# Moving every large on-chip buffer of a three-layer fp32 block kernel to a multiple of 2048 bytes

## The edit

`base` is rounded up to 2048 (it becomes 18432). Eight small buffers of 1856 bytes together go into the gap between the first free byte and `base`; the other eight go to the end of the memory, and `k.limit` comes down by their `TAIL`. The lower group moves up by 1920 bytes, the upper group down by 1856 (`x` goes to 139264), so that the large buffers of both begin at a multiple of 2048. The distance between the groups shrinks by 3776 bytes; distances within a group stay. No instruction, wait, size or transfer is added or removed.

```diff
+TAIL = 32 * -(-VEC_COLS // 8) + 6 * DC * 8 + 2 * (2 * DC * 4) + 4 * 32
...
-        base = -(-nc.sbuf_base // 64) * 64
+        base = -(-nc.sbuf_base // 2048) * 2048
...
-        at = 0
+        at = -(-nc.sbuf_base // 64) * 64 - base
...
-            at += -(-size // 64) * 64
+            at += -(-size // 32) * 32
...
+        k.ones = bump("ones", [P, P])
+        k.ident = bump("ident", [P, P])
+        k.pair_ones = bump("pair_ones", [P, P])
+        k.c_in = bump("c_in", [P, DC, 2])
+        k.c32 = bump("c32", [P, DC, 2])
+        k.c4 = bump("c4", [P, DC, 2, 2], F32R)
+        k.gain2 = bump("gain2", [P, DC])
+        k.shift2 = bump("shift2", [P, DC])
+        assert at <= 0
+        at = 0
...
-        k.ones = bump("ones", [P, P])
-        k.ident = bump("ident", [P, P])
-        k.eps_col = bump("eps_col", [P, 1])
-        k.vecs = bump("vecs_sb", [P, VEC_COLS])
...
-        k.shift2 = bump("shift2", [P, DC])
...
+        k.limit = at = (nc.sbuf_usable_end - base - TAIL) // 32 * 32
+        k.eps_col = bump("eps_col", [P, 1])
+        k.vecs = bump("vecs_sb", [P, VEC_COLS])
...
-        k.limit = nc.sbuf_usable_end - base
```

More of the change, by code:

```diff
@@ L4841, in build @@
         k.top = at
+        k.limit = at = (nc.sbuf_usable_end - base - TAIL) // 32 * 32
+        k.eps_col = bump("eps_col", [P, 1])
+        k.vecs = bump("vecs_sb", [P, VEC_COLS])
+        k.eps2_col = bump("eps2_col", [P, 1])
+        k.tick = bump("tick", [P, 1])
+        k.pick = bump("pick", [P, 2])
+        k.mod = bump("mod", [P, 6 * DC, 2])
+        k.gain1 = bump("gain1", [P, 2, DC])
+        k.shift1 = bump("shift1", [P, 2, DC])
+        assert at <= nc.sbuf_usable_end - base
         k.sq0, k.h320 = k.sq, k.h32
-        k.limit = nc.sbuf_usable_end - base
         k.arena = arena
```

## What the kernel has to compute

```python
def swiglu(x, w_gu, w_d):
    gate, up = jnp.split(x @ w_gu, 2, axis=-1)
    return (jax.nn.silu(gate) * up) @ w_d
...
x = x + 0.5 * rms_norm_2(swiglu(rms_norm_2(x, g[0]), ffn_wgu[i, 0], ffn_wd[i, 0]), g[1])
...
x = x + rms_norm_2(mix, g[3])
x = x + 0.5 * rms_norm_2(swiglu(rms_norm_2(x, g[4]), ffn_wgu[i, 1], ffn_wd[i, 1]), g[5])
```

## The kernel as it stood

| product | moving | stationary |
|---|---|---|
| 11, 12 | halves of `h_hi_buf`/`h_lo_buf` | `whi`/`wlo` |
| s1, s4 | halves of `h_hi_buf`/`h_lo_buf` | `sum_hi`/`sum_lo` |
| s2 | `mix_hi`/`mix_lo` | `sum_hi`/`sum_lo` |
| s3, 22 | `mix_hi`/`mix_lo` | `whi`/`wlo` |

### Profiler output for the unedited kernel

The page is one execution under the profiler, slowest core; times in us unless marked ns, Lnnn a source line. Parts: engine busy times, 40 slices in busy tenths (PEclk is TensorE's granted clock), DMA queues, the critical chain, the costliest instruction groups (busy, mean ns, idle before and its releaser), DMA issues.

```text
span 3101.5 us, 49298 instructions
## 1 busy us (share of the span) xinstructions
PE 3016.2 (97%) x19037; PEld 2555.3 (82%) x19037; DVE 2130.9 (69%) x3065; ACT 1528.4 (49%) x2263; POOL 65.0 (2%) x115
## 2 busy tenths in 40 slices
PE   7999999899999999998999999999999999999997
PEld 3888887688779898667878989789988787778996
DVE  5576666899878586775468857786764443588685
ACT  4454645677745354563245535454443332455452
POOL 1000000000000000300000000000000000000000
PEclk9999999899999999999999999999999999999999
DMA  5222222799823332110023232233232222223221
GB/s 226 89 75 76 80 81 83 268 373 379 336 68 109 109 107 89 62 62 19 17 68 102 107 104 102 84 114 109 102 103 82 76 85 78 80 76 123 102 102 68
DMA packets 97101, 354.81 MB, mean 114 GB/s; under 512 B 10896, under 2 KB 11280, under 8 KB 96528
## 3 DMA queue, kind: packets, MB, share of 16 engines
q1 hardware_dynamic: 92448, 334.54, 30.5%
q0 software_dynamic: 3168, 11.54, 1.0%
q10 hardware_dynamic: 1296, 6.11, 0.5%
HBM read 344.27 MB, written 7.86 MB: 114 GB/s over the span
## 4 chain that ended last, share of the span: by engine, by line
PE 89%; DVE 5%; ACT 4%; issue 1%; DMA 1%; POOL 0%; SPq 0%; ACTq 0%; DVEq 0%; POOLq 0%
PE bank L353 13%; PE bank L355 13%; PE bank L354 13%; PE bank L961 7%; PE bank L963 7%; PE bank L962 7%; PE bank L2812 2%; PE bank L2814 2%; PE bank L2813 2%; PE bank L557 2%; PE bank L558 1%; PE bank L562 1%; PE cbank L379 1%; PE bank L3969 1%; PE gbank L1646 1%
## 5 line engine op out<-in xcount | busy, mean ns | idle before, releaser
L325 ACT ACTIVATE whi<-raw 128x1024 fp32r<-128x1024 f32 x310 | 319.3, 1051 | 219.1 <-PE bank L355 182.3
L344 DVE TENSOR_TENSOR wlo<-raw,whi 128x1024 fp32r<-128x1024 f32 x310 | 375.6, 1222 | 70.3 <-ACT whi L325 69.3
L353 PE MATMUL bank<-h_hi_buf,whi 128*128 128x512 f32 x1008 | 410.1, 407 | 8.1 <-DVE h_lo_buf L493 5.1
L355 PE MATMUL bank<-h_hi_buf,wlo 128*128 128x512 f32 x1008 | 394.6, 391 | 0.0
L354 PE MATMUL bank<-h_lo_buf,whi 128*128 128x512 f32 x1008 | 394.2, 391 | 0.0
L353 PE MATMUL bank<-a_hi_buf,whi 128*128 128x512 f32 x832 | 324.9, 390 | 0.5 <-DVE wlo L344 0.5
L354 PE MATMUL bank<-a_lo_buf,whi 128*128 128x512 f32 x832 | 323.7, 389 | 0.0
L355 PE MATMUL bank<-a_hi_buf,wlo 128*128 128x512 f32 x832 | 323.7, 389 | 0.0
L353 PEld LDWEIGHTS bank<-h_hi_buf,whi 128*128 128x128 f32 x1008 | 190.1, 189 | 54.6 <-DVE h_lo_buf L493 6.8
L355 PEld LDWEIGHTS bank<-h_hi_buf,wlo 128*128 128x128 f32 x1008 | 190.0, 188 | 41.3
L354 PEld LDWEIGHTS bank<-h_lo_buf,whi 128*128 128x128 f32 x1008 | 190.4, 189 | 40.2 <-issue 4.1
(11 more groups left out here) (724 smaller groups left out, 7229.1 us busy)
## 6 DMA issues: line engine op xcount, KB each, us to landing
raw<-in_w SPq DMA_DIRECT2D x622, 512.0 KB, 4.0
held<-in_w SPq DMA_DIRECT2D x12, 512.0 KB, 16.5
x<-in_x ACTq DMA_DIRECT2D x2, 2048.0 KB, 11.2
sorted_y<-ysb POOLq DMA_DIRECT2D x6, 512.0 KB, 7.6
token_rows<-hrow POOLq DMA_DIRECT2D x4, 512.0 KB, 4.2
out<-x SPq DMA_DIRECT2D x8, 256.0 KB, 2.0
xc<-in_xc ACTq DMA_DIRECT2D x1, 1024.0 KB, 8.7
sorted_y<-zrow POOLq DMA_DIRECT2D x1, 512.0 KB, 3.1
```

What stands on the lines that cost most here:

```text
L325: act.activation(weights(k, g)[0], k.raw[:, g.slot, :], ACT.Copy).then_inc(k.split_hi, 2 * RING + 1 if first == COND_GROUPS * RING else 1)
L344: dve.tensor_tensor(lo, k.raw[:, g.slot, :], hi.bitcast(F32), ALU.subtract).then_inc(k.split_lo, 2 * RING + 1 if first == COND_GROUPS * RI ...
L353: pe.matmul(out, w_hi, hi, start=(t == 0), stop=False)
L355: return pe.matmul(out, w_lo, hi, start=False, stop=(t == tiles - 1))
```

## A guess before measuring

TensorE, busy 97%, was taken to bound the kernel by how quickly it starts matmuls, set by operand distance. +13.4 - 2.0 - 1.0 = +10.4 us gave 3111 us; own range 3106 to 3116, 8 in 10 3099 to 3117.

## On the chip

The kernel needs nearly the same time, 0.3% more.

The changed kernel takes 3112.14 us (median of 6 runs, 3107.96 to 3115.90), the kernel before 3102.21 us in the 6 runs beside it. The ratio is 1.003, with a 95% interval of 1.0018 to 1.0041: slower by 5.6 to 12.7 us, and by 9.9 on the medians. The forecast was +10.4 us, 3111 us.

A forecast was written before the change was run, and what follows sets the result against it.

The forecast's parts named there:

- The 256-column products: Line 961's seven-product segments: each pair goes from 9.87 to 10.08 us, over 64 pairs +13.4 us.
- s2's 1.44 as the price of all seven: Prices every product of a pair at that of `mix` moving, `sum` stationary, both in one group: 7 x 1.44 = 10.08 us.
- letting 11 rise as well: Product of `h` moving, `whi` stationary: 1.42 rises to 1.44 us, its quicker start coming from the product ahead.
- The rule that spoke against it: Skill text: TensorE reads moving operand and weights through independent ports, so no distance could matter and the sum would be 0.
- The experts: 512-column matmuls of slots 4 to 7: 504 go from 233.3 towards 226.7 ns, taken as -2.0 us, between 0 and 3.4.
- The context's projections: 192 pairs of a 512- and a 256-column matmul (`hc`, `whi`): 352 to 346.7 ns each, -1.0 us.
- 226.7 + 120.0: Context pair priced as 346.7 ns from the 512- and 256-column paces with both operands in one group.
- The ring: 512-column blocks of `h`, `a`, `whi`, `wlo`: all move by 1920 bytes together, distances and 226.7 ns stay, 0.
- VectorE, ScalarE, DMA, waits: Split times do not depend on offset; transfers keep size and order; hand-written waits stay: 0 each.
- No change: Rival: an operand's region matters, not its offset, so nothing moves; 3101 us, plus or minus 2; chance 0.23.
- Faster: Rival: starts at multiples of 2048 remove collisions, all 256-column products run at 1.36 us; -22 us, 3079 or below; chance 0.07.
- much slower: Rival: the ring's 512-column matmuls go from 226.7 to 233.3 ns, +20 us, some 3131 us; chance 0.04.

The follow-up runs named there:

- e1: Changed kernel with the upper group alone moved up by 192 bytes, restoring the old distance: 3103.47 us, ratio 1.000 to the kernel before.
- e2: Changed kernel with both groups moved up by 128 bytes, so no group begins at a multiple of 2048 and distances stay: 3113.98 us, ratio 1.0037.
- e7: Changed kernel with only the `sum_*` and `mix_*` buffers moved up by 256 bytes: 3119.66 us in one run.
- e9: Changed kernel with `h_*` and `mix_*` moved to 64 bytes past a multiple of 256, all weights and `a_*` at a multiple: 3107.47 us, ratio 1.0016.
- e11: Changed kernel in which each weight load of the seven products reads one column 128 times instead of 128 columns: 3096.94 us in one run.
- e10: As e9, with the moving operand of the down projections, `a_*`, 64 bytes past a multiple as well: 3111.76 us in one run.
- e5: Changed kernel with only the `sum_*` and `mix_*` buffers moved up by 192 bytes: 3099.83 us, ratio 0.9983 to the kernel before.
- e6: Changed kernel with `sum_*` moved up by 192 bytes and `mix_*` by 256: 3099.25 us in one run.
- e12: Changed kernel with `sum_*` moved up by 192 bytes and `mix_*` by 320: 3099.43 us, ratio 0.9984 to the kernel before.
- e3: Changed kernel with the whole upper group moved up by 64 bytes: 3104.11 us in one run.

## Review

### Why the prediction was right

**The 256-column products, +13.4 us: right, by the mechanism named.** The pair rose from 9.867 to 10.080 us in the means, and 64 x 0.213 = +13.6. e1 and e2 tie it to the distance. The choice of s2's 1.44 as the price of all seven, and letting 11 rise as well, held: 11 is at 1.440. That a price could be carried from one product to the others was luck in part. It rested on one pace for one distance; with all seven products at 0 that holds (1.440 in the changed kernel, e2 and e7), but at 64 the same method missed by 0.37 us a pair (e9: 9.52 expected, 9.893 measured).

The rule that spoke against it, the two independent read ports of the Trainium skill ("TensorE: Matmul & The Clock Gate", Part 2, step 1), does not describe these runs: with one instruction, one shape and one clock the pace went from 113.3 to 120.0 ns by addresses, and e11 changed it by the addresses that the weight load reads.

**The experts, -2.0 us: right.** Slots 4 to 7 came down from 233.3 to 228.3 ns, not to the 226.7 of the row that priced them, and slots 0 to 3 from 229.3 to 228.2. A likely reason for the latter, not tested by itself, is that they no longer follow a slower neighbour: in e1, where slots 4 to 7 are slow again, slots 0 to 3 are at about 229 again. The stage, from its first to its last matmul, became 254.06 - 251.98 = 2.1 us shorter.

**The context's projections, -1.0 us: the term that was mis-sized.** The pair of a 512- and a 256-column matmul went from 352.8 to 351.7 ns, not to 346.7; over 192 pairs that is -0.2 us. The step that failed is the sum "226.7 + 120.0" from two places where matmuls of one size follow one another. In alternation the halves are 234.9 and 116.8: the pace of a form is not a property of the form alone.

**The ring, VectorE, ScalarE, DMA, waits, 0: right.** The ring's means are 228.0 before and 228.1 after with `h`, 226.8 and 226.8 with `a`; the splits are 1050 and 1222 ns. The products of 384 columns, whose weight is one column repeated and whose distance went from 128 to 0, held 173.4 and 173.5 ns.

Sum of the measured terms: +13.6 - 2.1 - 0.2 = +11.3 us; the medians show +9.9, the profiled executions' spans 3110.8 - 3101.5 = +9.3. The 1 to 2 us between them lie inside the interval of 5.6 to 12.7. The clock explains part of it: the profiled execution before spent 64.4 us at the lower level, the one after 59.7, worth some 2 us by the price of e7's rows (an estimate). That the forecast of +10.4 came within 0.5 us of the medians is thus in part luck too.

**The rivals.** "No change" (the region counts, not the offset) is refuted by e1, in which 192 bytes bring back all of it. "Faster" and "much slower" rested on the common offset; e2 with both groups at 128 and the changed kernel with both at 0 run the pair at 10.080 us and the ring at 228.0 and 228.1 ns, so it has no part that these runs show.

**Open:** what in the memory the two reads share, and why one distance has a pace of 113.3 at one time and 117.8 at another, in e10 within one segment. The runs show that a move by 256 changes nothing, that 32 does, and that what went before counts; they don't give a rule by which the pace of a new layout could be foretold. e5, e6 and e12 can't be told from one another by time.

### What to carry to other kernels

Where TensorE is busy to 97%, read its pace from the starts of matmuls of one form, sorted by the operands' buffers: differences of a few ns between buffers were worth 13.6 us here, more than the longest wait, 7.8 us, while the shares of busy time stayed at 97%. Round starts are no merit in themselves: what counted here was the distance between the moving and the stationary operand modulo 256. Of the four distances tried, 0 was best for 512 columns in the experts and worst for the 256-column products, so offsets should be chosen by the group of products that uses a buffer (e5: one line added to the changed kernel, 0.17% below the kernel before). Try a distance on the chip in the very sequence in which it will run, look at every segment and not at one pair, and price no alternation from two uniform stretches.

### What the runs showed of the hardware that was not expected

- A 256-column fp32r matmul with a weight load of its own had steady paces of 113.3, 116.7, 117.8 and 120.0 ns at the same granted clock; the 512-column one 226.7, 229.2 and 233.3.
- One distance, 64, gave 113.3 ns in e6 and 117.8 in e9 for product after product, and in e12 a product took 1.366 us where e3 had 1.416. In e10 it gave both paces within one segment, with the same addresses in the same order.
- 32 bytes between the operands already moved the pair from 10.080 to 9.960 us, and 256 not at all.
- A load that reads one column over and over gave, at distance 0, 116.7 ns for every pair of operands, between the best and the worst of the loads that walk.
